# Opening stages reordered, layer norm moved into the down sweeps, down weights cast twice, and conv weights built in the weight ring for every tile

**Trace summary.** How to read it: one execution, slowest core, us unless ns; L and a number is a source line. 1 busy time by engine, 2 the same in 40 slices (tenths; PEclk the granted TensorE clock), 3 DMA queues, 4 the chain that set the end, 5 groups by cost and what they waited for, 6 DMA issues and landing times.

```text
span 1623.6 us, 25152 instructions; the slowest of 8 cores (1606.7 to 1623.6 us)
## 1 busy us (share of the span) xinstructions
PE 1449.9 (89%) x8112; PEld 692.2 (43%) x8112; DVE 889.2 (55%) x1721; ACT 890.8 (55%) x1326; POOL 471.7 (29%) x400
## 2 busy tenths in 40 slices
PE   4646996789997999989998999989997999899996
PEld 2422444334453445434453444434453445434443
DVE  5543546444584457644585446744576355744652
ACT  3134663555667266744668266654667356644851
POOL 0100334311353024510344024520344014520660
PEclk9867998899999999999998999999999999999999
DMA  9986499987684447734585456844577356734542
GB/s 201 219 254 155 120 209 207 231 189 215 196 245 172 147 150 230 253 123 151 184 247 185 133 172 212 267 123 140 192 227 217 118 170 200 251 117 146 182 150 97
DMA packets 153248, 300.19 MB, mean 185 GB/s; under 512 B 6560, under 2 KB 47648, under 8 KB 150944
## 3 DMA queue, kind: packets, MB, share of 16 engines
q1 hardware_dynamic: 130128, 262.14, 50.0%
q0 software_dynamic: 13200, 23.59, 9.8%
q10 hardware_dynamic: 9792, 12.86, 3.4%
HBM read 264.21 MB, written 45.09 MB: 191 GB/s over the span
## 4 chain that ended last, share of the span: by engine, by line
PE 64%; ACT 9%; DVE 9%; DMA 9%; issue 6%; ACTq 1%; POOL 1%; DVEq 0%; SPq 0%; POOLq 0%
PE ps L540 23%; PE ps L564 17%; PE ps L468 8%; PE ps L526 7%; DMA cu<-vt 3%; PE ps L447 3%; DMA ring<-wup 3%; PE ps L476 3%; PE ps L507 2%; DVE acc L923 2%; PE ps L514 1%; DVE acc L920 1%; DVE vb L829 1%; ACT bb L711 1%; DMA aph<-a 1%
## 5 line engine op out<-in xcount | busy, mean ns | idle before, releaser
L540 PE MATMUL ps<-ym,ring 128*128 128x512 bf16 x2816 | 635.0, 382 | 23.5 <-DVE uh L928 14.7
L998 POOL TENSOR_TENSOR acc<-acc,bb 128x511 f32<-128x511 f32 x176 | 223.9, 1272 | 933.2 <-DVE acc L925 933.2
L540 PEld LDWEIGHTS ps<-ym,ring 128*128 128x128 bf16 x2816 | 273.6, 98 | 354.6 <-issue 40.1
L564 PE MATMUL ps<-g,ring 128*128 128x512 bf16 x1408 | 321.8, 389 | 29.3 <-DVE uh L928 24.9
L709 ACT ACTIVATE acc<-ps,vecs_s 128x512 f32<-128x512 f32 x176 | 136.5, 775 | 274.1 <-PE ps L540 258.4
L920 DVE SCALAR_TENSOR_TENSOR acc<-ps,vecs_s,acc 128x510 f32<-128x510 f32 x176 | 131.4, 746 | 255.2 <-ACT bb L711 250.8
L564 PEld LDWEIGHTS ps<-g,ring 128*128 128x128 bf16 x1408 | 139.6, 100 | 207.7 <-issue 52.1
L957 POOL TENSOR_TENSOR g<-acc 128x512 bf16<-128x512 f32 x176 | 224.9, 1280 | 0.1
L468 PE MATMUL ps<-y,ring 128*128 128x512 bf16 x768 | 176.1, 384 | 0.7 <-DVE a L799 0.4
L714 ACT ACTIVATE acc<-ps,vecs_s 128x512 f32<-128x512 f32 x176 | 137.0, 779 | 39.3 <-PE ps L540 38.9
L923 DVE SCALAR_TENSOR_TENSOR acc<-ps,vecs_s,acc 128x510 f32<-128x510 f32 x176 | 131.1, 745 | 27.9 <-ACT acc L714 27.5
(11 more groups left out here) (109 smaller groups left out, 1202.5 us busy)
## 6 DMA issues: line engine op xcount, KB each, us to landing
ring<-kept SPq DMA_DIRECT2D x119, 1024.0 KB, 6.3
ring<-kept SPq DMA_DIRECT2D x56, 704.0 KB, 4.5
ring<-kept SPq DMA_DIRECT2D x28, 1152.0 KB, 8.0
kept<-ring SPq DMA_DIRECT2D x17, 1024.0 KB, 14.0
xb<-xt SPq DMA_DIRECT2D x16, 1024.0 KB, 9.3
out<-xb SPq DMA_DIRECT2D x32, 512.0 KB, 3.4
ring<-wup POOLq DMA_DIRECT2D x11, 1024.0 KB, 16.1
cu<-vt ACTq DMA_DIRECT2D x32, 256.0 KB, 7.9
```

The lines of the kernel that those rows point to most:

```text
L540: i = e.matmul(o, sv[:, k, col:col + 128], y[:, k, :], start=k == 0, stop=k == KD - 1)
L564: ins = e.matmul(o, rv[:, c, i * 128:(i + 1) * 128], g[:, 11 * h + c, :], start=h == 0 and c == 0, stop=h == 1 and c == 10)
L998: e.tensor_tensor(out=ag[:, 1:TT], in0=ag[:, 1:TT], in1=bbuf[q % 2][:, 0:TT - 1], op=ALU.add).then_inc(p_add, 1)
```

**Starting point.**

| | before |
|---|---|
| median of 3 runs | 1635.02 us (1627.93 to 1635.97) |
| profiled execution | 1625.15 us |
| span of the slowest core (core 6) | 1623.6 us |
| spans of the 8 cores | 1606.7 to 1623.6 us |
| TensorE busy (PE) | 1449.9 us (89%) |
| VectorE busy (DVE) | 889.2 us (55%) |
| ScalarE busy (ACT) | 890.8 us (55%) |
| GpSimd busy (POOL) | 471.7 us (29%) |
| mean granted TensorE clock of core 6 | 0.954 |
| DMA | 300.19 MB, mean 185 GB/s |

**Task.**

```python
def reference(x, ...):                         # x: (4, 8192, 1024) float32
    y = rms_norm(x, mix_norm_g)
    z = y @ w_in + b_in                        # value | gate | u | v, 512 each
    A = silu(LN(causal_dwconv31(value * sigmoid(gate))))
    v = LN(gelu(v)).reshape(blocks of 128 positions, 8 heads of 64)
    Bm = gelu(u) * (tril(w_spatial) @ v + b_spatial)
    h = x + concat[A, Bm] @ w_out
    y2 = rms_norm(h, ffn_norm_g)
    up = causal_dwconv3(y2 @ w_up)             # 2 * 2816 columns
    gate, val = split(up)
    h = h + (silu(gate) * val) @ w_down
    return rms_norm(h, final_norm_g)
```

**Modification.**

- The opening: the squares of tile 1 and the conv weights come in another order, each conv unit is an item of its own; U comes before the items `rs`; the norm of tile 2 (sq1, st1, r1, y1) is moved up into the output projection of the opening.
- Bulk transfers of the opening (casts past unit 5, keeps, loads) are held back until the transfers `ain` and `bk` of tile 1 have landed.
- Conv units: the first tile's are still built in free memory, no copy is kept. For tiles 2 to 8 VectorE builds each unit (16 operations of 128x1152 a tile) into a slot of the ring, at up pairs 6, 7, 9 and 11. The operands are bf16 now, and the 0/1 pattern is stored whole (128 columns) where it was broadcast along the last dimension.
- Down units are cast from float32 in pass 1 and in pass 2, and kept in pass 2.
- In the passes with a mixer, the items ME, lna, ra, lnb and sil go from up pairs 18 to 20 into the first two down sweeps; the squares for the next tile's norm go from behind the up pairs to pairs 19 and 20. Some stores of results (`fin`) move from pairs 14 and 15 to 11 and 13, and the load of x from 17 to 14. The mixer in pass 1 no longer starts two pairs late.
- The ring has 5 slots; small tiles share memory to make room.

```diff
-NSLOT = 4
+NSLOT = 5
...
+def source(u, m):
+
+    if u >= U_CV:
+        return "build"
+    return "cast" if m == 1 or (m == 2 and u >= U_DN) else "load"
+
+
+def kept_at(u):
+
+    return None if u >= U_CV else 2 if u >= U_DN else 1
...
-    p += [("sq1", 0), ("st1", 0), ("r1", 0), ("y1", 0, range(8))]
-    p += [("wsm", 0), ("cw", 0)]
-    p += [("sq1", 1), ("st1", 1), ("r1", 1), ("y1", 1, range(8)), ("cw", 1)]
+    p += [("sq1", 0, range(8)), ("st1", 0), ("r1", 0), ("y1", 0, range(8)), ("cw", 1, 0), ("cw", 1, 1)]
+    p += [("sq1", 1, range(8)), ("st1", 1), ("r1", 1), ("y1", 1, range(8)), ("cw", 1, 2), ("cw", 1, 3)]
     for c in (0, 2):
         for m in both:
             p += [("G", m, c), ("G", m, c + 1), ("sig", m, c), ("sig", m, c + 1)]
             p += [("V", m, c), ("V", m, c + 1), ("glu", m, c), ("glu", m, c + 1)]
-        p += [("cw", 2 + c // 2)]
-    p += [("ain", 1)]
+    p += [("keep", 0), ("ain", 1)]
     p += [("B", 0, 0), ("vb", 0, 0), ("B", 1, 0), ("vb", 1, 0), ("B", 1, 1), ("vb", 1, 1), ("B", 1, 2), ("vb", 1, 2),
-          ("B", 1, 3), ("vb", 1, 3)]
+          ("B", 1, 3), ("vb", 1, 3), ("wsm", 0)]
     p += [("gel", 0, (0,), ()), ("gel", 1, range(4), ())]
     p += [("C", 0, 0), ("C", 1, 0), ("cev", 0, 0), ("C", 0, 1), ("C", 1, 1), ("cev", 0, 1)]
     p += [("bn", 0, 0), ("bn", 1, 0), ("bn", 1, 1), ("bn", 1, 2), ("bn", 1, 3), ("rstd", 0), ("rstd", 1)]
     p += [("C", 0, 2), ("C", 1, 2), ("cev", 0, 2), ("C", 0, 3), ("C", 1, 3), ("cev", 0, 3)]
-    p += [("vln", 0), ("vln", 1), ("cev", 1, 0), ("cev", 1, 1), ("cev", 1, 2), ("cev", 1, 3), ("bk", 0), ("bk", 1)]
-    p += [("keepc", 2), ("keepc", 3)]
+    p += [("vln", 0), ("vln", 1), ("cev", 1, 0), ("cev", 1, 1), ("cev", 1, 2), ("cev", 1, 3)]
+    p += [("keep", 1), ("bk", 0), ("bk", 1), ("keep", 3)]
     if nt >= 2:
         p += [("x", 2)]
-    p += [("keepc", 0), ("keepc", 1)]
+    p += [("U", 0, c) for c in range(4)] + [("U", 1, c) for c in range(4)]
     p += [("rs", c) for c in range(4)]
-    p += [("U", 0, c) for c in range(4)] + [("U", 1, c) for c in range(4)]
     p += [("gel", 0, (), range(4)), ("gel", 1, (), range(4))]
     p += [("S", m, c) for m in both for c in range(4)] + [("mb", m, c) for m in both for c in range(4)]
     p += [("ylc", 0), ("ylc", 1), ("ME", 0), ("ME", 1)]
     p += [("lna", 0), ("lna", 1), ("ra", 0), ("ra", 1), ("lnb", 0, range(4)), ("sil", 0), ("lnb", 1, range(4)), ("sil", 1)]
+    if nt >= 2:
+        p += [("sq1", 2, range(8))]
     for u in (0, 4):
         for m in both:
             for k in range(u, u + 4):
                 p += [("O", m, k), ("xa", m, k)]
+        if nt >= 2 and u == 0:
+            p += [("st1", 2), ("r1", 2), ("hcp", 2)]
+        p += [("y1", 2, range(u, u + 4))] if nt >= 2 else []
     p += [("sq2", 0), ("st2", 0), ("r2", 0), ("y2", 0), ("sq2", 1), ("st2", 1), ("r2", 1), ("y2", 1)]
-    if nt >= 2:
-        p += [("sq1", 2), ("st1", 2), ("r1", 2), ("y1", 2, range(8)), ("hcp", 2)]
     if nt >= 3:
         p += [("x", 3)]
     for f in range(1, nt + 1):
@@ -126,10 +138,13 @@
             if f > 1:
                 p += {0: [("sq3", f - 1, (6, 7))], 1: [("st3", f - 1), ("r3", f - 1)],
                       2: [("fin", f - 1, 0), ("fin", f - 1, 1)], 6: [("fin", f - 1, 2), ("fin", f - 1, 3)],
-                      14: [("fin", f - 1, 4), ("fin", f - 1, 5)], 15: [("fin", f - 1, 6), ("fin", f - 1, 7)],
-                      17: [("x", t)] if t <= nt else []}.get(j, [])
+                      11: [("fin", f - 1, 4), ("fin", f - 1, 5)], 13: [("fin", f - 1, 6), ("fin", f - 1, 7)],
+                      14: [("x", t)] if t <= nt else []}.get(j, [])
+            if t <= nt:
+                p += {19: [("sq1", t, range(4))], 20: [("sq1", t, range(4, 8))]}.get(j, [])
             if mix:
-                at = j if f > 1 else j - 2 if j < 17 else 17 if j == 18 else None
+                p += {6: [("cw", m, 0)], 7: [("cw", m, 1)], 9: [("cw", m, 2)], 11: [("cw", m, 3)]}.get(j, [])
+            if mix:
                 p += {
                     0: [("G", m, 0), ("G", m, 1), ("sig", m, 0), ("sig", m, 1)],
                     1: [("V", m, 0), ("glu", m, 0), ("V", m, 1), ("glu", m, 1)],
@@ -147,17 +162,15 @@
                     13: [("C", m, 3), ("cev", m, 3)],
                     14: [("bk", m)],
                     17: [("ylc", m)],
-                    18: [("ME", m), ("lna", m), ("ra", m)],
-                    19: [("lnb", m, (0, 1))],
-                    20: [("lnb", m, (2, 3)), ("sil", m)],
-                }.get(at, [])
-        p += [("sq1", t)] if t <= nt else []
-        p += [("dn", f, 0, 0), ("dn", f, 1, 0)]
-        if mix and f == 1:
-            p += [("ME", m), ("lna", m), ("ra", m), ("lnb", m, range(4)), ("sil", m)]
-        p += [("dn", f, 0, 1), ("xd", f, 0)]
+                }.get(j, [])
+        if mix:
+            p += [("ME", m)]
+        p += [("dn", f, 0, 0)]
+        p += [("lna", m), ("ra", m)] if mix else []
+        p += [("dn", f, 1, 0)]
         p += [("st1", t), ("r1", t)] if t <= nt else []
-        p += [("dn", f, 1, 1), ("xd", f, 1)]
+        p += [("lnb", m, range(4)), ("sil", m)] if mix else []
+        p += [("dn", f, 0, 1), ("xd", f, 0), ("dn", f, 1, 1), ("xd", f, 1)]
...
-        sl = n % NSLOT
-        if m > 1:
-            loads[sl] += 16
-            load_val[n] = loads[sl]
-        else:
-            keeps[sl] += 16
-            keep_val[n] = keeps[sl]
-            casts[sl] += 16
-            cast_val[n] = casts[sl]
+        for due, count, val in ((source(u, m) == "cast", casts, cast_val), (source(u, m) == "load", loads, load_val),
+                                (kept_at(u) == m, keeps, keep_val)):
+            if due:
+                count[n % NSLOT] += 16
+                val[n] = count[n % NSLOT]
...
-        ym = sb("ym", [128, 2 * KD, TT], BF16)
-        y, mx = ym[:, 0:KD, :], ym[:, KD:2 * KD, :]
+        sym = sb("sym", [128, 3 * KD, TT], BF16)
+        sq, y, mx = sym[:, 0:KD, :], sym[:, KD:2 * KD, :], sym[:, 2 * KD:3 * KD, :]
         y1 = sb("y1", [128, KD, TT], BF16)
-        sq = sb("sq", [128, KD, TT], BF16)
...
+        cawb_t = sb("cawb", [128, 704], BF16)
...
-        cwt = [flat(g[:, 3:12, :]), flat(g[:, 12:21, :]), flat(xbuf[2][:]).bitcast(BF16)[:, 0:4608], flat(ym[:, 0:9, :])]
+        cwt = [flat(g[:, 3:12, :]), flat(g[:, 12:21, :]), flat(sym[:, 0:9, :]), flat(sym[:, 9:18, :])]
...
+        cawb = cawb_t[:]
+        caw = cawb[:, 0:576].rearrange("p (g d q) -> p g d q", g=16, d=NSH)
+        same = cawb[:, 576:704].rearrange("p (c q) -> p c q", q=NPH)
...
+                        e.wait_ge(wc[n % NSLOT], cast_val[n])
                     else:
-                        e.wait_ge(wc[n % NSLOT], cast_val[n])
+                        e.wait_ge(d_cw, 4 * it[1] - 4 + it[2] + 1)
...
-                    elif m > 1:
-                        e.wait_ge(pe_r2, max(m - 1, 2))
-                    for k in range(KD):
+                    elif m == 2:
+                        e.wait_ge(pe_c, n_cv(1, 2))
+                    elif m > 2 and it[2][0] == 0:
+                        e.wait_ge(pe_r2, m - 1)
+                    for k in it[2]:
                         if k % 4 == 0:
                             e.wait_ge(xl[m % NX][k // 4], 16 * (m // NX + 1))
                         i = e.activation(out=sq[:, k, 0:width1(m)], in_=x_of(m)[:, k, 0:width1(m)], func=AF.Square)
-                    i.then_inc(a_q1, 1)
+                    if it[2][-1] == KD - 1:
+                        i.then_inc(a_q1, 1)
...
-                    ch = it[1]
+                    ch = it[2]
+                    if m == 1:
+                        cw = cwt[ch]
+                        if ch == 0:
+                            e.wait_ge(cst2, 16)
+                            mine(e.tensor_copy(out=cawb, in_=consts[:, K_CA:K_TR]))
+                            own_done()
+                        elif ch == 2:
+                            e.wait_ge(pe_r1, 2)
+                    else:
+                        n = use_no[(U_CV + ch, m)]
+                        cw = ring[n % NSLOT]
+                        e.wait_ge(*unit_done(*uses[n - NSLOT]))
+                        if n - NSLOT in keep_val:
+                            e.wait_ge(wk[n % NSLOT], keep_val[n - NSLOT])
                     for q in range(4):
-                        w = cwt[ch][:, q * NSH * 128:(q + 1) * NSH * 128].rearrange("x (d c p) -> x d c p", d=NSH, p=NPH)
+                        w = cw[:, q * NSH * 128:(q + 1) * NSH * 128].rearrange("x (d c p) -> x d c p", d=NSH, p=NPH)
                         i = e.tensor_tensor(
                             out=w, in0=caw[:, 4 * ch + q, :, :].unsqueeze(2).to_broadcast([128, NSH, 32, NPH]),
-                            in1=same.unsqueeze(1).unsqueeze(3).to_broadcast([128, NSH, 32, NPH]), op=ALU.mult)
+                            in1=same.unsqueeze(1).to_broadcast([128, NSH, 32, NPH]), op=ALU.mult)
                     i.then_inc(d_cw, 1)
...
```

(92 more changed lines are left out.)

**After the run.** Run time went up by 1.8%.

| | before | after |
|---|---|---|
| median | 1634.97 us (1627.93 to 1635.97) | 1663.12 us (1661.87 to 1778.17) |
| span of the slowest core | 1623.6 us (core 6) | 1661.3 us (core 5) |
| mean granted TensorE clock of that core | 0.954 | 0.938 |
| TensorE / VectorE busy | 1449.9 / 889.2 us | 1462.0 / 978.8 us |
| start of the up pairs of tile 2 | 383.60 us | 365.33 us |

The change makes the kernel slower: the ratio is 1.0185, 95% interval 1.0149 to 1.0221. In some executions of any of these kernels, as in the one of 1778 us here, one die runs at a lower clock and the time is some per cent longer; they are in the medians and ranges given, but in no ratio and no comparison.

The account below looks back on a forecast made before the run. The prediction took TensorE to bound the kernel, busy for 1449.9 of 1623.6 us. Its sum was 1635 - 30 (waits) - 12 (clock) - 25 (opening) + 12 (building) = 1580 us, range 1545 to 1625 us.

Parts of the forecast that it names:

- The price of the building: Conv weights built on VectorE, 16 operations for each of seven tiles: some 0.7 us each, mostly beside TensorE, 12 us charged.
- the two waits at the end of the up pairs: TensorE's waits at the layer norm's means and the first down sweeps, 46.1 us in six tiles: 30 us won.
- the clock: Matmuls after those two waits run at a lower granted clock, 2 to 3 us a tile: 12 us won.
- the opening: Ahead of 400 us, 57 us of waits for norm, a transfer, a stall and cast weights: some 25 us saved.
- the wait at the first down sweeps: TensorE waits 24.9 us there until VectorE has read the last up pairs; counted among the 30 us won.
- the layer norm's means: They wait 21.2 us for ScalarE; at the head of the down sweeps the wait has four more pairs to pass in.
- The rival that the prediction named: bf16 building stays at 1348 ns, TensorE waits 13 us a tile in pairs 6 to 13: 1659 us; slower given 0.11.

**Why the prediction was wrong.**

**The main cause of the slowdown is the place of two kinds of items in SyncE's order.** In the passes with a mixer the change moved the last stores of results from up pairs 14 and 15 to 11 and 13, and the load of the next x from 17 to 14. SyncE takes its items in order and at each store waits for VectorE to have made the rows, so the stores at 14 and 15 had held its bulk transfers back while the small transfer of the convolution's output (1 MB in four pieces, issued by ScalarE at pair 14) was in flight. With the stores done earlier, ring loads and the x load are issued in the same microsecond as that transfer. Its median landing goes from 7.9 to 13.3 us, ScalarE waits 47.7 us for it in six tiles (1.1 us before), and TensorE waits 74.6 us for the PSUM banks behind it. With only these items put back, the changed kernel took 1600.7 us, ratio 0.984 to before instead of 1.0185: 3.5%, some 56 us. With only these items moved, the old kernel took 1679.4 us, ratio 1.034, some 55 us slower. Both directions agree.

The Trainium skill, page "DMA: Bandwidth & Descriptors", section "Queues, rings and completion order", says that each DMA engine takes packets in turn from the queue rows that have work. The trace fits that: in the tile at 854 us the four pieces land from 864.85 to 876.51 us, among SyncE's loads, which were issued in the same 4.4 us and land from 865.09 to 877.63 us. The small transfer does not stand behind the others, but it is slowed. In what order the packets went, no run shows.

**The step that failed: what the prediction left out.** It counted what layer norm, building and opening would do, and gave the moved stores and the moved x load no price at all, without a reason; they cost 56 us. With them put back, the ratio of 0.984 is 1608 us on the scale of the 1635 us before, inside the range of 1545 to 1625 us. The change's description lists them; a transfer of 2 MB landing beside the one that ScalarE waits for three pairs later should have had a term. The landing time of a piece in the list of transfers (7.9 us), set beside the three pairs of some 3.6 us until its use, left only about 3 us to spare (3 x 3.6 - 7.9). The trace before left none: in the tile at 845 us the last of the four pieces, issued 2 us after the first, landed at 857.10 us, and ScalarE had waited 0.34 us for it.

**The price of the building was too low.** The prediction took 0.7 us an operation, 11 us a tile, and charged 12 us in all. With three quarters of the building left out in six of seven tiles (72 of 112 operations) the changed kernel fell by 1.9%, and with the x load back at pair 17 by 2.2%: 32 and 36 us for that part alone. About half of this is waiting at the spatial products: 27.0 us, of which 8.4 us stay with a quarter of the building. In the tile of the lines below, the build at 824.11 us stands in VectorE's order right ahead of the normalised v (828.38 us), which these products read, and TensorE goes on at 830.53 us after 4.48 us idle. The other half is the clock behind such a wait: from 830.5 to 838 us it is 0.64, and the next up pair takes 5.62 us instead of 3.62. With the three quarters left out, TensorE's busy time fell by 19.1 us. A sum over the tile missed both.

Many operations were longer than thought, too, and which ones depends on what GpSimd does. Of the 112 operations among the up pairs, the 44 that run beside GpSimd's multiply (g<-acc) take 1171 to 1828 ns, and the 68 others 743 to 747 ns. Two builds of one tile, the first beside such a multiply as a whole, the second beside its last 0.6 us:

```profile
824.11 4.34 DVE L878 TENSOR_TENSOR ring<-cawb 128x1152 bf16<-128x1152 bf16 x4
824.71 1.79 POOL L978 TENSOR_TENSOR g<-acc 128x512 bf16<-128x512 f32 x1
...
840.59 1.27 POOL L978 TENSOR_TENSOR g<-acc 128x512 bf16<-128x512 f32 x1
841.30 3.18 DVE L878 TENSOR_TENSOR ring<-cawb 128x1152 bf16<-128x1152 bf16 x4
```

4.34 us against 3.18 us for the same four operations, and the multiply itself goes from 1.27 to 1.79 us. No run took GpSimd's work away, so this rests on the trace alone. The Trainium skill, page "SBUF — State Buffer", section "Who interferes with whom", says that a VectorE instruction with two SBUF inputs contends with a GpSimd instruction that reads SBUF; the trace agrees.

**The gains came near the forecast, one of them by luck.** It forecast 30 us from the two waits at the end of the up pairs, 12 us from the clock and 25 us from the opening, 67 us together. No run measured them alone; the traces give some 60 us.

- The waits, in the changed kernel with the stores and the x load put back: the wait at the first down sweeps (24.9 us) is gone. The one at the layer norm's means (21.2 us) was to pass in the four pairs more that the means were given. It mostly moved: the up pairs now wait 18.3 us instead of 1.6, while ScalarE does eight operations for the layer norm (842.18 to 847.17 us in one tile) and reads no bank of an up pair. 24.9 + 21.2 - 16.7 is 29.4 us; that this is 30 is luck.
- The clock: with the x load at pair 17 and three quarters of the building left out, TensorE was busy for 1162.2 us in the seven passes instead of 1174.0 before, 11.8 us less for the same work (the cores of one execution differ by some 6 us in this). With the whole building it was 1174.4 us: the waits that the building makes take this back.
- The opening is 18.3 us shorter.

Put together: some 60 us won, less the building, which is 36 us (23.6 us more of waiting at the spatial products, 27.1 instead of 3.5 us, and 12.2 us of clock, 1174.4 - 1162.2), is 24 us faster, beside 26 measured with the stores and the x load put back (0.984). With the 56 us of the moved items it is 32 us slower, beside 28 measured. The 60 and the 36 us are estimates: both use the run with three quarters of the building left out, in which a quarter of its price still is.

**The clock went the other way in the kernel as it was changed.** The waits moved, they did not go, and the new ones are longer: the mean granted clock fell from 0.954 to 0.938. With stores and x load put back it was 0.954.

**The rival that the prediction named came near the time for another reason.** It gave 1659 us if the bf16 operations took 1348 ns as before, with 13 us of waiting in pairs 6 to 13 of each tile. The operations took 1019 ns on average (median 746 ns), the wait at the spatial products in those pairs is 4.5 us a tile, and the stall that decided stands at pair 20.

**What to carry to other kernels.**

Where one queue issues bulk transfers in order, the items on which it waits are also what keeps bulk away from a small transfer that a compute engine needs soon; before moving one, list what is issued within its landing time, and price it by the landing times and the first use of the small one. Work added to an engine with slack on the whole must be set against the order inside the tile: ask which result stands behind it, and for how long. When a change has several parts and some look like bookkeeping, each part gets a term in the sum, zero only with a reason.

**What the runs showed of the hardware that was not expected.**

A bf16 multiply of two SBUF operands over 128x1152 takes 743 to 747 ns in the 68 cases among the up pairs where GpSimd's multiply of float32 does not run, and 1171 to 1828 ns in the 44 where it does. GpSimd's multiply is stretched with it: 1252 to 1287 ns in the 148 cases without such a build beside it, up to 1797 ns in the 28 with one.

One wait of 4.5 us of TensorE cost 2 us more behind it: the granted clock was 0.64 in the 7.5 us that followed.

A transfer of 4 x 256 KB on ScalarE's queue landed in 7.2 to 7.9 us where SyncE's queue was quiet for some 3 us, and in 10.2 to 13.3 us among its ring loads and the x load (medians of a piece, all runs).
